# A layer with two sparse attentions on 8 cores: two projection units joined to one of 448 columns, and key transposes shared by both groups

### What does this kernel compute?

```python
def rms_norm(x, g):
    y = x * lax.rsqrt(jnp.mean(x * x, axis=-1, keepdims=True) + EPS)
    return y * g

# SEQ = 1024, D_MODEL = 1024, HEAD_DIM = 64, 8 + 8 heads in 2 + 2 groups
proj = rms_norm(x, norm_g) @ w_in          # all columns in one product
(q_a, c_kv, q_idx, k_idx, w_idx, z_a,      # 512, 128, 512, 64, 8, 512
 q_b, k_cmp, v_cmp, k_slc, v_slc, k_win, v_win, g_b, z_b) = jnp.split(proj, PROJ_SPLITS, axis=-1)
q_a = rms_norm(q_a, q_norm_a)
k_a, v_a = jnp.split(rms_norm(c_kv, kv_norm_a) @ w_kv_up_a, 2)   # "up"
k_a = rms_norm(k_a, k_norm_a)
# A: score = sum_h w_idx * relu(q_idx . k_idx), top 256 tokens of each row, softmax over those
o_a = dsa_attention(q_a, k_a, v_a, q_idx, k_idx, w_idx, bias_a)
# B: three branches (compressed, selected blocks, window of 512), mixed by gates
k_c, v_c = rms_norm(compress(k_cmp), k_norm_cmp), compress(v_cmp)
k_s = rms_norm(k_slc, k_norm_slc)
k_w = rms_norm(k_win, k_norm_win)
o_b = nsa_attention(q_b, k_c, v_c, k_s, v_slc, k_w, v_win, sigmoid(g_b + b_gate_b), bias_b)
out = x + concat([o_a * silu(z_a), o_b * silu(z_b)]) @ w_out
```

### Which lines change?

The narrow unit and the ks unit of a tile become one unit, sk, whose 448 columns lie side by side in the three slots: the order of columns in the narrow chunk changes and the slots become one wide buffer. The 32 columns of index weights and gates stand now behind the query indices' 256. The ks units thus run in the first stage, before the search, and ks chunks are loaded early. Keys of both groups are written once, 128 columns in all, and one transpose gives both; group 0 has its high part in rows 0 to 63 and its remainder in the other half, group 1 the other way round. Two token tiles share one transposition step, and evictions are one instruction for each group (64 rows by 256 columns). The mean's factor moves into the square's scale, so the root of all three sums is one call. ORDER, ATTENTION, the order of loads and the engines that split each chunk are new throughout: kc.2 stands behind the start of the search now, the high parts of KC, QB0 and QA0 and the low parts of QB0, QB1, Z1 and KW are VectorE's in the middle, where KC, KS, QA0 and QA1 (high) and KS, QA1, Z0, Z1 and KW (low) were.

```diff
-SMALL_W = P + HD + NH + 3 * NH
-WI_AT = P + HD
-N_WG = SMALL_W - WI_AT
+N_WG = NH + 3 * NH
+SM_W = P + HD
+SMALL_W = N_WG + SM_W
 XQ_AT = 3
-(CH_SM, CH_QI0, CH_QI1, CH_KC, CH_QB0, CH_QB1, CH_KS, CH_QA0, CH_QA1, CH_Z0, CH_Z1, CH_KW, CH_Z2, CH_Z3, CH_O0) = range(15)
-CHUNK_COLS = [C_QI, C_QI + CW, C_KC, C_QB, C_QB + CW, C_KS, C_QA, C_QA + CW, C_ZA, C_ZA + CW, C_KW, C_ZB, C_ZB + CW]
+(CH_SM, CH_QI0, CH_KS, CH_QI1, CH_KC, CH_QB0, CH_QB1, CH_QA0, CH_QA1, CH_Z0, CH_Z1, CH_KW, CH_Z2, CH_Z3, CH_O0) = range(15)
+CHUNK_COLS = [C_QI, C_KS, C_QI + CW, C_KC, C_QB, C_QB + CW, C_QA, C_QA + CW, C_ZA, C_ZA + CW, C_KW, C_ZB, C_ZB + CW]
...
-    narrow = np.concatenate([w_in[:, C_CKV:C_CKV + P], w_in[:, C_KI:C_KI + HD + NH], w_in[:, C_GB:C_GB + 3 * NH]], axis=1)
+    narrow = np.concatenate([w_in[:, C_WI:C_WI + NH], w_in[:, C_GB:C_GB + 3 * NH], w_in[:, C_CKV:C_CKV + P], w_in[:, C_KI:C_KI + HD]], axis=1)
...
 
 
 ORDER = """
-scale.0 root.0 scale.1 high.dve.SM low.dve.SM.0 sq.0 spread root.1 sq.1 root.2 x.0 sq.2 scale.2 x.1 low.dve.SM.1 sq.3
-scale.3 x.2 root.3 high.act.QI0 sq.4 sq.5 scale.4 gains root.4 root.5 sm.0 x.3 sm.1 scale.5 x.4 norm.sm.0
-low.dve.QI0.0 root.6 sm.2 sq.6 tr.sm.0 norm.sm.1 scale.6 low.dve.QI0.1 high.act.QI1 x.5 sm.3 low.dve.QI1.0 sq.7
-norm.sm.2 qi.0 root.7 xv.6 norm.sm.3 scale.7 sq.8 tr.sm.1 low.dve.QI1.1 root.8 high.dve.KC tr.qi.0 scale.8 sm.4 sm.5
-x.7 norm.sm.4 qi.1 norm.sm.5 tr.sm.3 tr.sm.2 x.8 low.pool.KC.0 low.pool.KC.1 sm.6 sigmoid norm.sm.6 sm.7 tr.sm.5
-tr.sm.6 norm.sm.7 low.pool.KC.2 low.pool.KC.3 tr.qi.1 tr.sm.4 kc.0 tr.sm.7 rest.kc.0 score.0 score.1 score.2 score.3
-high.dve.KS kc.1 out.kc.0 low.dve.KS.0 score.4 high.act.QB0 pos score.5 kc.2 low.dve.KS.1 out.kc.1 score.6 out.kc.2
-low.pool.QB0.0 score.7 search out.kc.3 bit.30 low.pool.QB0.1 low.pool.QB0.2 low.pool.QB0.3 bit.29 bit.28 kc.3 bit.27
-bit.26 ks.0 up.0 high.dve.QA0 high.act.QB1 bit.25 low.pool.QB1.0 norm.ks.0 low.pool.QB1.1 qb.0 low.pool.QB1.2 ks.1
-norm.up.0 low.pool.QB1.3 cmp up.1 low.pool.QA0.0 bit.24 low.pool.QA0.1 add bit.23 bit.22 norm.ks.1 bit.21
-low.pool.QA0.2 tr.ks.0 bit.20 bit.19 up.2 ks.2 gate.0 low.pool.QA0.3 cmpout rows.qb.0 norm.up.1 norm.ks.2 qb.1 bit.18
-norm.up.2 tr.up.0 qa.0 high.dve.QA1 up.3 ks.3 low.dve.QA1.0 tr.up.1 up.4 bit.17 low.dve.QA1.1 tr.ks.1 tr.kc.0
-low.dve.Z0.0 norm.ks.3 norm.up.3 ks.4 high.act.Z0 tr.qb.0 norm.ks.4 low.dve.Z0.1 tr.ks.2 qa.1 bit.16 rows.qb.1 tr.up.2
-norm.up.4 bit.15 tr.up.3 bit.14 ks.5 up.5 norm.ks.5 rows.qa.0 tr.ks.3 norm.up.5 low.dve.Z1.0 low.dve.Z1.1 high.act.Z1
-z.0 tr.ks.4 tr.ks.5 ks.6 bit.13 tr.up.4 up.6 low.dve.KW.0 high.act.KW tr.up.5 norm.ks.6 low.dve.KW.1 norm.up.6 bit.12
-bit.11 z.1 ks.7 tr.ks.6 up.7 norm.ks.7 kw.0 norm.up.7 bit.10 tr.qb.1 tr.up.6 rows.qa.1 low.pool.Z2.0 bit.9 bit.8
-low.pool.Z2.1 low.pool.Z2.2 high.act.Z2 bit.7 kw.1 norm.kw.0 low.pool.Z2.3 kw.2 tr.kw.0 tr.qa.1 high.act.Z3 norm.kw.1
-tr.up.7 bit.6 tr.ks.7 kw.3 kw.4 norm.kw.2 bit.5 norm.kw.3 tr.kw.1 bit.4 low.pool.Z3.0 kw.5 bit.3 bit.2 kw.6
-low.pool.Z3.1 norm.kw.4 kw.7 bit.1 norm.kw.5 norm.kw.6 tr.kw.4 low.pool.Z3.2 tr.kw.2 tr.qa.0 bit.0 norm.kw.7 tr.kw.3
-low.pool.Z3.3 z.2 tr.kw.5 select.0 tr.kw.7 z.3 tr.z.0 tr.kw.6 tr.z.1
+scale.0 spread sq.0 root.0 sq.1 gains root.1 x.0 scale.1 high.act.SM scale.2 low.dve.SM.0 root.2 sq.2 high.act.KS
+low.dve.SM.1 low.dve.KS.0 sq.3 root.3 low.dve.KS.1 xv.1 high.dve.QI0 x.2 sk.0 sq.4 root.4 sq.5 sk.1 scale.3 scale.4
+xv.3 scale.5 rt.sk.0 sq.6 norm.sm.0 norm.ks.0 norm.sm.1 x.4 norm.ks.1 low.dve.QI0.0 sk.2 qi.0 low.dve.QI0.1 tr.ks.0
+scale.6 xv.5 norm.sm.2 root.5 rt.sk.1 root.6 norm.ks.2 rt.sk.2 sq.7 scale.7 root.7 high.dve.QI1 sk.3 sq.8 root.8 x.6
+norm.sm.3 low.dve.QI1.0 low.dve.QI1.1 rt.sk.3 tr.sm.0 norm.ks.3 scale.8 sk.4 pos tr.sm.1 rt.sk.4 qi.1 tr.sm.2 sigmoid
+tr.ks.1 xv.7 rt.sk.5 sk.5 norm.sm.4 x.8 norm.ks.4 tr.sm.3 norm.sm.5 norm.ks.5 sk.6 norm.sm.6 high.dve.KC tr.ks.2
+tr.sm.4 low.pool.KC.0 tr.qi.0 sk.7 tr.sm.6 low.pool.KC.1 kc.0 norm.ks.6 low.pool.KC.2 high.dve.QB0 rt.sk.6 norm.sm.7
+tr.sm.5 rest.kc.0 norm.ks.7 tr.qi.1 tr.ks.3 tr.sm.7 out.kc.0 kc.1 low.dve.QB0.0 score.0 score.1 score.2 low.pool.KC.3
+score.3 score.4 score.5 rt.sk.7 score.6 score.7 out.kc.1 high.act.QB1 out.kc.2 low.dve.QB0.1 low.dve.QB1.0 search
+bit.30 kc.2 rt.up.0 bit.29 up.0 kc.3 out.kc.3 qb.0 low.dve.QB1.1 bit.28 up.1 bit.27 norm.up.0 bit.26 high.dve.QA0
+bit.25 cmp norm.up.1 rows.qb.0 bit.24 low.pool.QA0.0 add bit.23 up.2 bit.22 low.pool.QA0.1 high.act.QA1 low.pool.QA0.2
+bit.21 tr.up.0 rt.up.1 up.3 low.pool.QA0.3 gate.0 bit.20 bit.19 bit.18 norm.up.2 low.pool.QA1.0 qb.1 cmpout
+low.pool.QA1.1 low.pool.QA1.2 low.pool.QA1.3 norm.up.3 qa.0 high.act.Z0 bit.17 up.4 bit.16 tr.qb.0 tr.kc.0 up.5 bit.15
+norm.up.4 rt.up.2 low.pool.Z0.0 low.dve.Z1.0 low.pool.Z0.1 low.dve.Z1.1 low.pool.Z0.2 low.pool.Z0.3 norm.up.5 qa.1
+bit.14 tr.up.1 rows.qb.1 high.act.Z1 tr.up.2 low.dve.KW.0 z.0 bit.13 up.6 high.act.KW up.7 norm.up.6 low.dve.KW.1
+bit.12 tr.qb.1 high.act.Z2 z.1 rows.qa.0 rt.up.3 rows.qa.1 norm.up.7 low.pool.Z2.0 kw.0 bit.11 low.pool.Z2.1 rt.kw.0
+bit.10 tr.qa.1 low.pool.Z2.2 bit.9 kw.1 bit.8 high.act.Z3 norm.kw.0 rt.kw.1 low.pool.Z2.3 low.pool.Z3.0 rt.kw.2 bit.7
+norm.kw.1 rt.kw.3 bit.6 bit.5 kw.2 kw.3 low.pool.Z3.1 tr.kw.0 bit.4 rt.kw.4 kw.4 bit.3 norm.kw.2 rt.kw.5 norm.kw.3
+tr.qa.0 norm.kw.4 bit.2 tr.up.3 kw.5 norm.kw.5 tr.kw.1 bit.1 kw.6 norm.kw.6 kw.7 norm.kw.7 z.2 low.pool.Z3.2
+low.pool.Z3.3 bit.0 rt.kw.6 tr.kw.3 rt.kw.7 select.0 z.3 tr.kw.2 tr.z.0 tr.z.1
...
-qk.0 qk.1 qk.2 high.act.O0 dscale.0 qk.3 dscale.1 dscale.2 qk.4 low.pool.O0.0 qk.5 t.0 dscale.3 qk.6 t.1 low.pool.O0.1
-pscale.4 qk.7 pscale.5 low.pool.O0.2 pv.0 select.1 t.2 t.3 pv.1 qk.8 low.pool.O0.3 pscale.7 qk.9 tv.4 pv.2 pv.3
-low.pool.O1.0 t.5 t.6 pv.4 dscale.8 low.pool.O1.1 dscale.6 qk.10 select.2 t.7 select.3 t.8 low.pool.O1.2 low.pool.O1.3
-pv.5 qk.11 qk.12 pscale.10 t.9 dscale.9 t.10 pv.6 select.4 pv.7 qk.13 select.5 pv.8 dscale.11 t.11 low.pool.O2.0 t.12
-qk.14 dscale.13 pv.9 qk.15 pv.10 pv.11 dscale.12 t.13 qk.16 qk.17 dscale.14 pscale.15 t.14 qk.18 qk.19 pv.12 pv.13
-pscale.16 qk.20 pscale.17 t.15 select.6 low.pool.O2.1 qk.21 dscale.18 t.16 pv.14 tv.17 qk.22 qk.23 pscale.22 dscale.19
-low.pool.O2.2 pscale.20 pv.15 pv.16 pv.17 pscale.23 t.18 dscale.21 qk.24 low.pool.O2.3 t.19 qk.25 low.pool.O3.0 tv.20
-qk.26 pv.18 dscale.24 t.21 pv.19 dscale.25 pv.20 tv.22 low.pool.O3.1 qk.27 low.pool.O3.2 tv.23 t.24 qk.28
-low.pool.O3.3 qk.29 pv.21 dscale.27 t.25 t.26 pv.22 dscale.26 y.1 pv.23 pv.24 pscale.28 pv.25 t.27 t.28 qk.30 qk.31
-pscale.30 tv.29 ylow.1 pv.26 pscale.31 pv.27 pv.28 pscale.29 outb.0 outb.1 t.30 pv.29 t.31 t.32 pv.30 y.0 pv.31 pv.32
-ylow.0
+qk.0 qk.1 qk.2 qk.3 pscale.0 pscale.1 high.act.O0 qk.4 pscale.2 qk.5 qk.6 low.pool.O0.0 tv.0 t.1 pscale.3 qk.7 t.2
+low.pool.O0.1 pscale.5 pscale.4 low.pool.O0.2 low.pool.O0.3 high.act.O1 pv.0 select.1 pv.1 pscale.7 t.3 low.pool.O1.0
+qk.8 dscale.6 tv.4 pv.2 qk.9 qk.10 dscale.8 select.2 low.pool.O1.1 select.3 t.5 t.6 pv.3 pv.4 t.7 low.pool.O1.2 t.8
+low.pool.O1.3 qk.11 pscale.10 t.9 qk.12 qk.13 pv.5 t.10 low.pool.O2.0 pv.6 dscale.9 pv.7 pscale.12 select.4 pv.8
+pscale.13 t.11 qk.14 qk.15 dscale.11 pv.9 pscale.14 pv.10 qk.16 t.12 qk.17 pv.11 t.13 qk.18 qk.19 pv.12 dscale.15
+pv.13 tv.14 pscale.17 qk.20 low.pool.O2.1 t.15 qk.21 pscale.19 t.16 dscale.16 select.5 pv.14 t.17 qk.22 select.6
+low.pool.O2.2 pv.15 pv.16 pv.17 dscale.18 t.18 dscale.22 pscale.21 qk.23 qk.24 pscale.20 tv.19 pv.18 pscale.23 qk.25
+pscale.24 tv.20 t.21 qk.26 pv.19 dscale.25 pv.20 tv.22 pscale.26 qk.27 t.23 qk.28 dscale.27 pv.21 low.pool.O2.3 t.24
+qk.29 low.pool.O3.0 tv.25 low.pool.O3.1 qk.30 pv.22 pv.23 pv.24 t.26 y.1 pv.25 t.27 pscale.29 tv.28 ylow.1 pv.26 pv.27
+low.pool.O3.2 pv.28 t.29 dscale.28 qk.31 dscale.31 outb.0 tv.30 pv.29 tv.31 dscale.30 outb.1 t.32 pv.30 pv.31 pv.32
+low.pool.O3.3 y.0 ylow.0
...
+SLOT_OF = "1 0 2 0 0 1 2 0 1 2 0 1 2 0 1 0 2 3"
+
+LOADS = """
+x.0 eye x.1 c.SM small x.2 c.KS cmp_small x.3 x.4 c.QI0 x.5 x.8 x.6 x.7 c.QI1 causal c.KC c.QB0 c.QB1 cmp_weights
+c.QA0 c.QA1 c.Z0 c.Z1 c.KW c.Z2 c.Z3 strip.c strip.w strip.b c.O0 c.O1 c.O2 strip.a c.O3 x_res
...
-        raw01, low01 = overlay(2 * KT * CW, "w_raw01", "w_low01")
-        raw2, low2 = overlay(KT * CW, "w_raw2", "w_low2")
-        pair = [o[:, :].rearrange("p (k c) -> p k c", k=KT)
-                for o in (raw01, low01, sb("w_high01", [P, 2 * KT * CW]))]
-        ring = [[o[:, :, n * CW:(n + 1) * CW] for o in pair] for n in range(2)]
-        ring.append([o[:, :].rearrange("p (k c) -> p k c", k=KT) for o in (raw2, low2, sb("w_high2", [P, KT * CW]))])
+        o_raw, o_low = overlay(SLOTS * KT * CW, "w_raw", "w_low")
+        tall = [o[:, :].rearrange("p (k c) -> p k c", k=KT) for o in (o_raw, o_low, sb("w_high", [P, SLOTS * KT * CW]))]
...
-        N_NAT = 4
+        N_NAT, N_NATK = 3, 4
         nat = sb("nat", [P, N_NAT, 2 * P])
+        natk = sb("natk", [P, N_NATK, P])
...
```

(142 more changed lines are left out.)

157 lines of the change are left out of this document (72 added, 85 removed).

### Where does the old version spend its time?

How to read it: one execution, slowest core, us unless ns; L and a number is a source line. 1 busy time by engine, 2 the same in 40 slices (tenths; PEclk the granted TensorE clock), 3 DMA queues, 4 the chain that set the end, 5 groups by cost and what they waited for, 6 DMA issues and landing times.

```text
span 253.3 us, 5071 instructions; the slowest of 8 cores (249.3 to 253.3 us)
## 1 busy us (share of the span) xinstructions
PE 234.7 (93%) x1796; PEld 208.0 (82%) x1796; DVE 196.2 (77%) x395; ACT 157.1 (62%) x488; POOL 131.6 (52%) x162
## 2 busy tenths in 40 slices
PE   8749999799999999999999999999798799999995
PEld 3539999798788898989999999998575677668985
DVE  0596787922676897998999999999999999898232
ACT  4459595563746528766969699465995448657020
POOL 2133384715008315987642379663089976898400
PEclk9999999999999999999999999999889979999999
DMA  6999409427000296047064550399920001800002
GB/s 156 302 330 328 142 1 211 132 91 166 1 0 3 84 257 160 0 128 206 2 168 166 152 183 5 78 214 214 363 103 5 0 0 38 213 4 1 3 0 83
DMA packets 16555, 29.70 MB, mean 117 GB/s; under 512 B 1169, under 2 KB 13329, under 8 KB 15506
## 3 DMA queue, kind: packets, MB, share of 16 engines
q1 hardware_dynamic: 16528, 29.38, 41.8%
q10 hardware_dynamic: 2, 0.00, 0.0%
HBM read 28.86 MB, written 0.52 MB: 116 GB/s over the span
## 4 chain that ended last, share of the span: by engine, by line
PE 39%; DVE 33%; DMA 14%; ACT 7%; issue 5%; SPq 1%; POOL 0%; DVEq 0%; ACTq 0%; POOLq 0%
PE ps L1281 10%; DVE selmask L1053 10%; DMA w_raw<-in_w_chunks 10%; PE ps L1277 9%; DMA x_in<-in_x 4%; DVE w_low L1011 4%; PE ps L1399 3%; PE ps L1449 3%; PE ps L1461 3%; PE ps L1321 3%; PE ps L1240 2%; ACT attention L973 2%; PE ps L1434 2%; PE ps L1406 2%; DVE topk_state L1074 2%
## 5 line engine op out<-in xcount | busy, mean ns | idle before, releaser
L703 POOL TENSOR_TENSOR w_low<-w_raw,w_high 128x512 fp32r<-128x512 f32 x36 | 51.8, 1440 | 34.6 <-ACT w_high L782 32.1
L1281 PE MATMUL ps<-w_high,ht_parts 128*128 128x256 f32 (+1 forms) x384 | 51.5, 288 | 0.0
L1281 PEld LDWEIGHTS ps<-w_high,ht_parts 128*128 128x128 f32 x384 | 48.1, 196 | 0.3
L1053 DVE TENSOR_SCALAR_CACHE_REDUCE selmask<-score,topk_state 128x1024 bf16<-128x1024 f32 x33 | 44.0, 1334 | 1.0
L769 ACT ACTIVATE junk<-ps 128x64 bf16<-128x64 f32 (+2 forms) x74 | 16.8, 246 | 18.7 <-PE ps L1281 18.7
L1281 PE MATMUL ps<-w_low,ht_parts 128*128 128x256 f32 (+1 forms) x192 | 26.4, 280 | 0.0
L670 POOL TENSOR_SCALAR ssq<-ssq 128x1 f32<-128x1 f32 (+2 forms) x24 | 6.9, 289 | 36.1 <-ACT va L803 18.5
L1281 PEld LDWEIGHTS ps<-w_low,ht_parts 128*128 128x128 f32 x192 | 24.3, 192 | 0.0
L782 ACT ACTIVATE w_high<-w_raw 128x2048 fp32r<-128x2048 f32 x10 | 19.4, 1938 | 4.4 <-DMA w_raw<-in_w_chunks 4.4
L671 POOL TENSOR_TENSOR ssq<-ssq,minus_half 128x1 f32<-128x1 f32 (+2 forms) x24 | 20.7, 861 | 2.5
L1281 PE MATMUL ps<-w_high,hq_parts 128*128 128x256 f32 (+1 forms) x160 | 21.9, 289 | 0.0
(11 more groups left out here) (193 smaller groups left out, 545.2 us busy)
## 6 DMA issues: line engine op xcount, KB each, us to landing
w_raw<-in_w_chunks SPq DMA_DIRECT2D x16, 1024.0 KB, 7.9
x_in<-in_x SPq DMA_DIRECT2D x8, 512.0 KB, 12.8
attention<-in_lines SPq DMA_DIRECT2D x8, 256.0 KB, 7.2
w<-in_w_cmp SPq DMA_DIRECT2D x1, 1024.0 KB, 6.1
wo_raw<-in_w_chunks SPq DMA_DIRECT2D x1, 1024.0 KB, 7.7
w_raw<-in_w_narrow SPq DMA_DIRECT2D x1, 896.0 KB, 9.9
attention<-in_lines SPq DMA_DIRECT2D x4, 192.0 KB, 7.1
x_in<-in_xq SPq DMA_DIRECT2D x1, 512.0 KB, 10.4
```

Source lines behind the costliest of these rows:

```text
L703: nc.gpsimd.tensor_tensor(lo.bitcast(F32R), raw, hi, ALU.subtract).then_inc(s_wlo_pool, 1)
L1053: link(nc.vector.tensor_scalar(selmask[:, :], score, at, start, op, ALU.add, accum_out=into))
L1281: last = mm(bank[:, 0:w.shape[1]], h.bitcast(F32R), w, start=begin, stop=end)
```

### How fast was the old version?

| what | value |
|---|---|
| time, median of 3 runs | 254.8 us (254.34 to 256.54) |
| profiled execution | 255.09 us, span of the slowest core 253.3 us |
| granted TensorE clock, mean of each core | 0.973 to 1.000 |
| TensorE matmul busy | 234.7 us (93%) |
| VectorE busy | 196.2 us (77%) |
| ScalarE busy | 157.1 us (62%) |
| GpSimd busy | 131.6 us (52%) |
| chain that ended last | PE 39%, DVE 33%, DMA 14%, ACT 7% |
| first step of the attention's maxima on that chain (L1163) | 178.66 us |

### What was expected?

TensorE bounds the kernel up to the first bit, VectorE from there to the attention. Search starting at about 100 us, middle 89.3 to about 76.4 us, attention at most 0.5 us less: about 2.7 us gained, 252.0 us, range 247.5 to 256.5.

### What happened to the run time?

The kernel now needs 2.2% more time.

The changed kernel took 261.27 us (median of 4 runs, 260.62 us the lowest) beside 255.67 us for the kernel before in the same session: ratio 1.0217, interval 1.0152 to 1.0282. It is slower by 5.6 us.

What follows compares the result with a forecast made beforehand.

Steps and rivals of the forecast that it cites:

- the credit taken for kc.2: Ahead of the search: kc.2 moves behind the search's start, taking 5.4 us off the delay, for a net 12 us.
- What a joined unit costs: First stage, TensorE: a unit of 448 columns costs about 4.8 us; a joined tile saves 0.6 us, eight 4.6 us.
- The added matmuls: Ahead of the search, TensorE: all ks products add 8 x 2.1 = 17 us, ks transposes 1 us.
- What the middle gives back: First bit to attention: VectorE loses 3.9 and 5 us of work, about 4 us idle; 89.3 us become about 76.4 us.
- The attention: Last stage: one more high copy on ScalarE, five scales fewer but four more copies on VectorE; gain 0.5 us at most.
- The way to the other side: First unit awaits two chunks; search 15 us later, middle returns 9 us: about 260 us; slower by over 1%, chance 0.18.

### Why was the prediction wrong?

The prediction was 252.0 us, 247.5 to 256.5 us, a gain of about 2.7 us; measured was 261.3 us, a loss of 5.6 us (ratio 1.0217, 1.0152 to 1.0282). The range didn't hold it. The mechanism was the right one as far as it goes: matmuls move ahead of the search, whose start is late by that, and VectorE's middle is shorter. What failed is the credit taken for kc.2, a unit of 5.4 us that leaves the stretch ahead of the search: the start moved by 17.8 us where 11 to 12 us were forecast. The middle also gave back 2 us less than forecast on the profiled cores, and 3.6 us less in the mean of all. The two together turn the sign.

**Main cause: the search starts 17.8 us later, and the work behind it shrinks by less.** The search's first bit starts at 106.4 us instead of 88.6 us (mean of the eight cores). The middle from there to the attention gives back only 9.3 us (79.0 us for 88.2 us), the attention 1.3 us. The delay is complete before kc begins: its first matmul moved from 56.3 us to 74.5 us, by 18.2 us, and from there to the first bit both kernels take 32 us. In that first stage the changed kernel's TensorE ran without a gap (busy 54.30 of 54.30 us), and eight joined units of 4.9 us for eight narrow ones of 2.66 us are 18 us. That this time counts ahead of the search and not behind its start is shown. With 11.8 us of ks matmuls left out of the changed kernel, ahead of the start, the first bit came 5.3 us earlier, the span fell by 5.0 us, and the ratio went from 1.0217 to 1.0054. With about 15 us of ks matmuls (128 of 0.120 us) left out of the kernel before, behind the start, the time didn't change (ratio 0.9987, 0.9943 to 1.0032).

- *What a joined unit costs: right in size.* Predicted 4.8 us, measured 4.87 to 4.96 us. A row of 48 matmuls and 5.34 us in the trace of the kernel before was taken for two units of 256 columns; it was two narrow units, and a unit of 256 columns took 2.87 us. A narrow unit's 24 matmuls took 2.66 us, 0.111 us each, at 192 columns. So joining saves about 0.6 us a tile, as forecast, both prices having been a little low. The Trainium skill, "TensorE: Matmul & The Clock Gate", section "LDWEIGHTS (loading the stationary operand)", gives a load as its columns divided by 1.2 in ns; an estimate from that page is 107 ns for 128 columns. The trace agrees in the spacing of matmuls, 111 ns at 192 columns and 120 ns at 256; the rows of the loads themselves overlap the matmuls and don't show a load's length apart (193 to 196 ns each). By that rule joining saves because the wide unit loads each tile once instead of twice.
- *That kc.2, leaving for behind the search's start, takes 5.4 us off the delay: the step that failed.* The added matmuls were priced well (17 us and 1 us for transposes; kc starts 18.2 us later). The credit came to 0.4 us: from kc's first matmul to the first bit 32.4 us became 31.9 us on the profiled cores. Before, TensorE paced this stretch: the scores stood among kc's three units, which covered VectorE's adding, and the counting began at once behind the last score. After, seven scores follow one another at VectorE's pace, 1.39 us each, and behind them stand two half splits, one of which waits for ScalarE's high copy. So the last score was added 25.3 us after kc's first matmul instead of 28.6 us, 3.3 us gained of the 5.4 us, and the counting began 2.9 us behind the last score instead of at once. The description of the change puts the splits of QB0 and QB1 into the middle; in fact the high copies of KC and QB0, both low halves of QB0 and the first of QB1 run ahead of the first bit, and behind it VectorE has the high copy of QA0 and five low halves. VectorE's timeline in the kernel before, the last score and the first counting:

```profile
84.33 1.28 DVE L1130 SCALAR_TENSOR_TENSOR score<-relu,cmp_buffers,score 128x1024 f32<-128x1024 f32 x1 [0.99 <-ACT relu L894]
85.65 1.22 DVE L1053 TENSOR_SCALAR_CACHE_REDUCE selmask<-score 128x1024 bf16<-128x1024 f32 x1
```

and in the changed kernel:

```profile
90.04 9.62 DVE L1182 SCALAR_TENSOR_TENSOR score<-relu,cmp_buffers,score 128x1024 f32<-128x1024 f32 x7
99.58 1.22 DVE L1061 TENSOR_TENSOR w_low<-w_raw,w_high 128x1024 fp32r<-128x1024 f32 x1
101.43 1.23 DVE L1061 TENSOR_TENSOR w_low<-w_raw,w_high 128x1024 fp32r<-128x1024 f32 x1 [0.63 <-ACT w_high L824]
102.58 1.21 DVE L1105 TENSOR_SCALAR_CACHE_REDUCE selmask<-score 128x1024 bf16<-128x1024 f32 x1
```

- *Undoing that block didn't help.* With four scores ahead of kc.1 and the high copy and three halves behind the first bits, in one run, the first bit came only 0.5 us earlier, since the scores then waited for the last evictions of keys and queries, and the middle grew by 5.8 us. The span was 5.1 us longer. So the block by itself isn't the loss: in this order the waits of the scores were open without kc.1 ahead of them.
- *What the middle gives back: forecast too high by 2 us on the profiled cores.* Predicted 8.9 us of VectorE's work and 4 us of its idle time, 12.9 us. Measured on the profiled cores 8.2 us and 2.6 us, 10.9 us (9.3 us in the mean of all cores). TensorE stood idle for 10.4 us there instead of 1.8 us, so most of what was freed on it bought nothing.
- *The attention: 0.5 us predicted, 1.3 us measured.* Right in direction, and small.
- *The way to the other side, named in the prediction* (the start 15 us later, the middle giving back 9 us, about 260 us) came close in its numbers, in part by luck: the reason given for the later start, two chunks to wait for ahead of the first unit, was a small part, as the first unit started at 20.2 us instead of 19.0 us.

**How much of it is ks, how much the rest: open in part.** Without any ks work the changed kernel took 254.9 us (ratio to the kernel before 0.9965, 0.9924 to 1.0007) and the kernel before 251.7 us (0.9821, 0.9726 to 0.9916). So ks costs 6.4 us in the one and 4.6 us in the other, a difference within the noise, and 1.4%, 3.7 us, of the 5.6 us of loss stays with no ks in either. The first bit stood at 98.4 us without ks, 9.8 us later than in the kernel before without it. So the 18 us of matmuls are what binds the first stage as it stands, and behind them lies a second chain over GpSimd's roots and the evictions and splits of ScalarE and VectorE. With ks gone altogether it still held the start 9.8 us late; up to 2 us of that, an estimate, is a slower clock, since TensorE waits there (mean granted clock 0.96 from 20 to 65 us). It doesn't come from the weight slot that ks's chunk holds: with the slot freed the first bit moved by 1.1 us and the time not at all (ratio 0.9985). Which steps of the order, or of the shared transposes and their buffers, make the second chain wasn't separated.

**The two parts of the change.** The joined unit is a good unit at that place: taken apart there, the kernel took 272.1 us (ratio 1.0598 for 1.0217), about 10 us more. Some 5 us of them are matmuls and 3 us waits of TensorE for ScalarE's copies, probably as each tile then holds two of the four accumulation banks. But a joined unit can only stand where its narrow half must, ahead of the search. The shared transposes and evictions by group, alone on the schedule of the kernel before, took 259.1 us (ratio 1.0128, 1.0075 to 1.018): 24 transposes fewer were no gain, and something in the new buffers or in the steps of two tiles costs 1.3%. The extra root calls on GpSimd, one for each tile, aren't it (259.8 us, ratio 1.0118, with them); the cause stays open. The 1.3% is near the 1.4% that stays without ks, but no run shows that the two are the same.

### What carries over to other kernels?

Where a serial loop on one engine is the middle of a kernel, the end is that loop's start plus what the looping engine has to do behind it. Price every other engine's work by the side of the start on which it stands: here 11.8 us of TensorE were worth 5 us ahead and 15 us nothing behind. What can be won ahead ends at the next chain, which here lay 5 us behind the first. Before joining two units because the wide one is cheaper, ask which half had been free where it was. And a unit that leaves the stretch ahead of such a loop is a credit only if the rest of that stretch isn't paced by another engine.
